# Building the convolution's diagonal stacks in place on GpSimd in every step, instead of storing them once and reading them back

### What does this kernel compute?

```python
D_MODEL = 1024; BATCH = 8; SEQ = 4096; DEPTH = 4; DEC_BATCH = 32; DEC_SEQ = 32
D_INNER = 2048; CONV_WIDTH = 31; CONV_HIST = 30
...
def conv_mixer(a, hist, w, b, ng, nb):
    # a (B,T,E) GLU output, hist (B,CONV_HIST,E); causal depthwise conv then LayerNorm and swish.
    h = jnp.concatenate([hist.astype(a.dtype), a], axis=1)   # (B, 30+T, E)
    y = lax.conv_general_dilated(h, w[:, None, :], window_strides=(1,), padding='VALID',
                                 dimension_numbers=('NWC', 'WIO', 'NWC'),
                                 feature_group_count=D_INNER) + b
    y = jax.nn.silu(layernorm(y, ng, nb))
    return y, h[:, -CONV_HIST:]
...
        elif kind == 1:
            p = h @ conv_in_w[j]                                   # (B,T,3E)
            a, gl, z = p[..., :D_INNER], p[..., D_INNER:2 * D_INNER], p[..., 2 * D_INNER:]
            y, st = conv_mixer(a * jax.nn.sigmoid(gl), conv_hist[j], conv_w[j], conv_b[j],
                               conv_norm_g[j], conv_norm_b[j])
            out = (y * jax.nn.silu(z)) @ conv_out_w[j]
```

### What was edited?

The stack is no longer stored to or read from DRAM: the array `dgq`, its 16 stores and its 128 loads are gone. In each step of the conv layer GpSimd multiplies the tile's tap weights by the identity straight into `wdt`, which has three buffers instead of two, two steps ahead of `taps` instead of one.

```diff
+NWD = 3
...
-    wdt = sb("wdt", [128, 2, 1024], BF16)
+    wdt = sb("wdt", [128, NWD, 1024], BF16)
...
-    def gen_dg(ct):
-        hf = ct % 2
-        wc = par[:, P_CONVW + ct * 32:P_CONVW + ct * 32 + 32]
-        S.add("pool", lambda e, hf=hf, wc=wc: e.tensor_tensor(
-            out=dgs[:, hf * 1024:(hf + 1) * 1024].rearrange("p (a b) -> p a b", b=32),
...
-        S.add("sp", lambda e, ct=ct, hf=hf: [e.dma_start(out=dgq[ct], in_=dgs[:, hf * 1024:(hf + 1) * 1024])],
-              reads=[("dgs", hf)], writes=[("dgq", ct)], dkey=("dgs", hf))
...
-            if g == 0 and l == 0:
-                for m in range(4):
-                    gen_dg(4 * gq + m)
...
-        def load_wd(ct):
-            w2 = ct % 2
-            S.add("sp", lambda e, w2=w2, ct=ct: [e.dma_start(out=wdt[:, w2, :], in_=dgq[ct])],
-                  reads=[("dgq", ct)], writes=[("wdt", w2)], dkey=("wdt", w2))
+        def gen_wd(ct):
+            w2 = ct % NWD
+            wc = par[:, P_CONVW + ct * 32:P_CONVW + ct * 32 + 32]
+            S.add("pool", lambda e, w2=w2, wc=wc: e.tensor_tensor(
+                out=wdt[:, w2, :].rearrange("p (a b) -> p a b", b=32),
+                in0=wc.unsqueeze(2).broadcast_to([128, 32, 32]),
+                in1=bc[:, B_IDENT:B_IDENT + 32].unsqueeze(1).broadcast_to([128, 32, 32]), op=ALU.mult),
+                reads=[], writes=[("wdt", w2)])
...
         def taps(ct):
             b = ct % NASH
-            w2 = ct % 2
+            w2 = ct % NWD
...
-            if 0 <= st - 2 < 16:
-                load_wd(st - 2)
+            if 0 <= st - 1 < 16:
+                gen_wd(st - 1)
             if 0 <= st - 3 < 16:
                 taps(st - 3)
```

More of the change, by code:

```diff
@@ L114, in build_program @@
     wq = dram("wq", [NCH, 128, 2048], BF16, "Internal")
-    dgq = dram("dgq", [16, 128, 1024], BF16, "Internal")
     asc = dram("asc", [16, 128, CPAD + SEQ], BF16, "Internal")
@@ L159, in build_program @@
     stg2d = stg[:, :, :].rearrange("p a b -> p (a b)")
-    dgs = vraw[:, :].bitcast(BF16)
     vrawB = ym2d[:, 0:4096].bitcast(F32)
@@ L320, in outproj @@
                 reads=[*PK(tile), XK(G, m)], writes=[XK(G, m)])
-    def gen_dg(ct):
-        hf = ct % 2
-        wc = par[:, P_CONVW + ct * 32:P_CONVW + ct * 32 + 32]
-        S.add("pool", lambda e, hf=hf, wc=wc: e.tensor_tensor(
-            out=dgs[:, hf * 1024:(hf + 1) * 1024].rearrange("p (a b) -> p a b", b=32),
-            in0=wc.unsqueeze(2).broadcast_to([128, 32, 32]),
-            in1=bc[:, B_IDENT:B_IDENT + 32].unsqueeze(1).broadcast_to([128, 32, 32]), op=ALU.mult),
-            reads=[], writes=[("dgs", hf)])
-        S.add("sp", lambda e, ct=ct, hf=hf: [e.dma_start(out=dgq[ct], in_=dgs[:, hf * 1024:(hf + 1) * 1024])],
-              reads=[("dgs", hf)], writes=[("dgq", ct)], dkey=("dgs", hf))
     def pool_layer(G, g, gbase, cbase, j, l, skip_norm=False, pre_out=None):
```

### Where does the old version spend its time?

The page is one execution under the profiler, slowest core; times in us unless marked ns, Lnnn a source line. Parts: engine busy times, 40 slices in busy tenths (PEclk is TensorE's granted clock), DMA queues, the critical chain, the costliest instruction groups (busy, mean ns, idle before and its releaser), DMA issues.

```text
span 5604.6 us, 91104 instructions; the slowest of 8 cores (5568.9 to 5604.6 us)
## 1 busy us (share of the span) xinstructions
PE 4316.9 (77%) x31392; PEld 2672.7 (48%) x31392; DVE 2389.9 (43%) x4036; ACT 1490.5 (27%) x2782; POOL 768.2 (14%) x1184
## 2 busy tenths in 40 slices
PE   3555667677888788987888678886798777997787
PEld 2434545333446566632436457632445546753343
DVE  2412415424465153643455234551636335462445
ACT  2323445213222142213122132221322122221322
POOL 3200112001111021201112021200121011210110
PEclk8877889888999889998999889998899888998898
DMA  6665577454343624445344643447244453445442
GB/s 202 241 181 163 179 282 273 143 142 134 127 135 120 159 63 148 135 135 144 112 145 137 129 111 104 130 129 169 92 155 132 115 124 95 140 142 137 127 125 94
DMA packets 348337, 805.57 MB, mean 144 GB/s; under 512 B 88816, under 2 KB 174192, under 8 KB 332144
## 3 DMA queue, kind: packets, MB, share of 16 engines
q1 hardware_dynamic: 330608, 736.82, 45.1%
q10 hardware_dynamic: 17280, 62.92, 2.7%
HBM read 692.70 MB, written 106.90 MB: 143 GB/s over the span
## 4 chain that ended last, share of the span: by engine, by line
PE 49%; DVE 16%; DMA 13%; ACT 7%; issue 7%; SPq 5%; POOL 2%; ACTq 0%; DVEq 0%; POOLq 0%
PE ps L246 36%; DMA stg<-wst 6%; DMA wdt<-dgq 6%; PE ps L526 3%; PE ps L258 3%; SPq L508 2%; PE ps L679 2%; ACT slots L215 2%; DVE rs L294 2%; DVE sA L375 2%; PE ps L310 2%; DVE sB L380 2%; DVE sA L384 2%; SPq L511 1%; DVE dbuf L400 1%
## 5 line engine op out<-in xcount | busy, mean ns | idle before, releaser
L246 PE MATMUL ps<-h,slots 128*128 128x272 bf16 (+1 forms) x13056 | 2064.7, 319 | 250.6 <-ACT seqb L365 90.3
L246 PEld LDWEIGHTS ps<-h,slots 128*128 128x128 bf16 x13056 | 1291.0, 100 | 999.2 <-issue 323.5
L246 PE MATMUL ps<-ym,slots 128*128 128x272 bf16 (+1 forms) x5376 | 809.3, 313 | 2.2 <-DVE x L318 2.2
L246 PEld LDWEIGHTS ps<-ym,slots 128*128 128x128 bf16 x5376 | 526.2, 98 | 279.5 <-issue 3.0
L526 PE MATMUL ps<-ym,wdt 128*32 128x276 bf16 (+2 forms) x6144 | 343.2, 388 | 362.0 <-DMA wdt<-dgq 361.5
L526 PEld LDWEIGHTS ps<-ym,wdt 128*32 128x32 bf16 x6144 | 203.2, 116 | 485.7 <-issue 436.8
L365 ACT ACTIVATE seqb<-ps 128x272 f32<-128x272 f32 (+3 forms) x512 | 172.4, 391 | 766.4 <-PE ps L246 239.4
L633 POOL TENSOR_TENSOR ym<-big,t 128x512 bf16<-128x512 f32 x192 | 206.3, 1099 | 1236.5 <-ACT big L625 1233.7
L369 POOL COPY pool_hp<-seqb 128x15 f32<-128x15 f32 x256 | 152.2, 594 | 1458.3 <-ACT seqb L365 1458.3
L679 PE MATMUL ps<-slots,h 128*128 128x256 bf16 (+1 forms) x2304 | 279.5, 287 | 91.8 <-DVE h L296 91.8
L469 DVE TENSOR_TENSOR agb<-ps,t 128x272 bf16<-128x272 f32 (+3 forms) x256 | 99.0, 429 | 582.6 <-ACT t L456 582.6
(11 more groups left out here) (92 smaller groups left out, 3755.9 us busy)
## 6 DMA issues: line engine op xcount, KB each, us to landing
slots<-wq SPq DMA_DIRECT2D x840, 512.0 KB, 3.7
stg<-wst SPq DMA_DIRECT2D x120, 1024.0 KB, 7.9
ym<-asc SPq DMA_DIRECT2D x512, 129.8 KB, 3.9
wq<-slots ACTq DMA_DIRECT2D x120, 512.0 KB, 7.6
wdt<-dgq SPq DMA_DIRECT2D x128, 256.0 KB, 4.9
asc<-agb SPq DMA_DIRECT2D x128, 128.0 KB, 2.7
yT<-big SPq DMA_DIRECT2D x64, 256.0 KB, 2.3
x<-xT SPq DMA_DIRECT2D x32, 256.0 KB, 6.0
```

The lines of the kernel that those rows point to most:

```text
L246: inst = e.matmul(psap(tile, bi, n), lhsT=lhs_fn(k), rhs=rhs_fn(k, c0, n), start=(k == 0), stop=(k == nk - 1))
```

### What were the times without the change?

| what | value |
|---|---|
| time, median of 3 runs | 5573.23 us (5571.89 to 5597.72) |
| time of the profiled execution | 5606.45 us |
| span of its slowest core | 5604.6 us |
| TensorE matmul busy | 4316.9 us (77%) |
| VectorE, ScalarE, GpSimd busy | 2389.9, 1490.5, 768.2 us |
| mean granted TensorE clock, slowest core | 0.887 |
| DMA moved | 805.57 MB, 144 GB/s |
| chain that ended last: TensorE, VectorE, DMA, SP queue | 49%, 16%, 13%, 5% |
| of it DMA wdt<-dgq | 6% |
| 1190 to 1260 us (conv, second group): DMA share, GB/s | 0.77, 191 |

### What was predicted before the run?

The prediction took TensorE's waits for the stack's load in the convolution stage as the bound: 270 us of waits plus 50 us of faster taps, 320 us off 5573, gives about 5255 us, range 5170 to 5380.

### What happened to the run time?

The kernel now needs 5.3% less time.

| what | before | changed |
|---|---|---|
| time | 5573.23 us, median | 5275.07 and 5316.96 us |
| ratio | 1 | 0.9472, 95% interval 0.9365 to 0.9578 |
| span of core 3 in the profiled execution | 5582.2 us | 5255.4 us |

The change made the kernel faster: the ratio sets the mean of these two executions, 5296.0 us, against the mean of four of the kernel before, 5591.4 us.

The account below looks back on a forecast made before the run.

Parts of the forecast that it names:

- the taps waited for a stack: Convolution stage: 361.5 us of TensorE's idle time before tap matmuls ends with the stack's landing, issued one step before use.
- 270 us of gaps gone: Convolution stage: of 361.5 us of TensorE waits on the stack, 270 us were expected to go.
- 50 us of faster tap matmuls: Convolution stage: tap matmuls at 1.91 instead of 2.68 us per tile would save 99 us, of which 50 was taken.
- the 99 us: Convolution stage: saving if all 128 tiles' taps ran in 1.91 us instead of 2.68 us.
- the read-back next in line: Convolution stage: read-back arrives last, 8.3 us against 11.8 us of two steps; slack about 3 us odd groups, 1 us even.
- waits to stay in the last four steps: Convolution stage: the rest of 361.5 us beyond 270 stays in the last four steps, group 0 and even groups.
- strongest objection: Convolution stage: crowded DMA delays read-backs, an equal wait on them replaces the stack's, GpSimd writes slow gating; 5600 us; slower 0.02.
- GpSimd's work hides: Convolution stage: GpSimd, nearly idle, builds a stack in 2.1 us two steps ahead, hidden behind a step.
- main term: Convolution stage: 270 us of waits gone plus 50 us of faster taps, 320 us off 5573.
- a lead of two steps: Convolution stage: GpSimd builds each stack in 2.1 us two steps ahead, so the building hides behind a step.

### Why was the prediction right?

A *stack* below is the set of diagonal matrices that the tap matmuls of one channel tile use; the *convolution stage* is the stretch of a group from its first projection of the convolution to its last tap matmul; the *read-back* (`ym<-asc`) is the transfer that brings a gated tile back in its shifted layout.

- **The main cause.** The kernel got faster chiefly because TensorE no longer waits for a stack to arrive by DMA. The forecast said that the taps waited for a stack whose load was issued one step before its use, behind other transfers of an in-order queue, and that building it on GpSimd would take that wait away. This is what happened. On one core the waits for the stack fell from 348.4 us to none, and the eight convolution stages from 1312.5 to 1020.5 us, 292.0 of the 326.8 us that the span lost. The wait needed both a late issue and a slow landing: reading the stack back as before, but two steps ahead into three buffers, gained 213.7 us of the stages with 134.5 us of the wait left, and building it on GpSimd with the old lead of one step and the old two buffers gained 296.5 us. The shares of the two therefore can't be told apart by adding. Whether the load's bytes or its place in the queue left those 134.5 us stays open.
- **The sum in the stage.** The forecast counted 270 us of gaps gone and 50 us of faster tap matmuls, 320 in all. Measured on that core: idle time before the taps 350.8 to 97.1 us, 253.7 gone, and tap matmuls 336.0 to 276.9 us, 59.1 gone, together 312.8. The other matmuls of the stages took 17.5 us less as well, which the forecast did not count. Against that, the waits of the first group's mean matmuls (those that sum a tile for the LayerNorm) for ScalarE, which also converts weights as they land in that group, grew from 37.5 to 75.8 us, which it did not count either; that group's stage gained only 13.6 us. That leaves the 292.0.
- **The clock.** That the tap matmuls would run faster without the gap is seen in the granted clock of the fourth group's stage, 0.86 before and 0.96 after. On the slowest core of the kernel before, in the second group, a tile's taps after a gap of 4.01 us took 3.44 us, and the next tile's, without one, 1.91 us. The views of these two stretches give a granted clock of 0.56, near the lower of its two levels (1.2 of 2.4 GHz), and 1.00 (the three last numbers are clock, DMA share and GB/s):

```profile
1284.40:1288.00 3.60, 3.56 (x33) 1.39 (x34) 0.00 (x0) 0.00 (x0) 0.00 (x0) 0.56 0.88 140
1288.00:1293.50 5.50, 5.50 (x50) 2.28 (x49) 1.44 (x2) 1.12 (x2) 0.00 (x0) 1.00 0.60 224
```

Not every gap did this. After one of 3.45 us in the same stage the taps took 1.91 us:

```profile
1269.11 1.91 PE L526 MATMUL ps<-ym,wdt 128*32 128x512 bf16 x32 [3.45 <-DMA wdt<-dgq]
```

The forecast took half of the 99 us that it would have been if every tile's taps had become fast, and 59.1 us came.
- **What comes last next.** The forecast put the read-back next in line, and expected waits to stay in the last four steps, in the first group and in the even groups, which carry the sample positions. The remaining 92.7 us of waits on read-backs lie almost so: 52.2 us before the last four of a stage's sixteen tiles, 31.9 us before the other tiles of the even groups, and 8.6 us before the other tiles of the odd ones. Its strongest objection, that crowded transfers would put the same wait on the read-back, is real but small: in the fourth group's stage the DMA share rose from 0.68 to 0.79 and the read-back's landing from 4.1 to 5.3 us, yet TensorE waited 8.0 us for it there, against 40.5 us for the stack before.
- **What the forecast left out, first.** It gave the removed stores of the stacks no value. In the first layer each store had made the sync queue wait for GpSimd, 95.8 us in 16 waits, with the weights' loads behind it. The layer went from 301.9 to 233.3 us. With the stacks built there again but not stored it took 236.0 us, so the stores and not the building were the cost.
- **What it left out, second.** It held that GpSimd's work hides because GpSimd is nearly idle in the stage. It does hide there, but the first three stacks of each convolution have nothing to wait for and are built in the pool layer before, where they stretch VectorE's sums from 0.70 to 2.2 us and more, on the path that feeds TensorE. TensorE's waits for the pooled tiles grew from 73.3 to 112.2 us (7.6 us of these in the first layer), and the stretches between convolutions by 34.0 us over seven groups. With the first stack held back until the first gated tile these waits were 74.4 us, the stretches returned to 2932.1 us (2935.1 before) and the kernel took 5224.64 to 5228.9 us.
- **Why the number came out.** 292.0 + 68.6 - 34.0 is 326.6 us, against 320 forecast. The size of the main term was right to a tenth. That the total came closer than that is luck: two terms that the forecast left out, the stores and the early stacks, came to 35 us together and covered the main term's shortfall of 28.
- **A detail that was not needed.** The forecast leaned on a lead of two steps. With one step and two buffers the kernel took 5261.48 to 5287.72 us, like the changed one.

### What carries over to other kernels?

When an engine waits for a transfer that carries the same small data every time, look first at how long before its use it is issued and at what stands ahead of it in its queue; an earlier issue into one more buffer brought most of the gain here (213.7 of 292.0 us), and making the data on an idle engine brought all of it, even without the earlier issue (296.5 us). In an in-order queue a store whose source is not ready holds back the loads behind it (95.8 us of waits here, and 66 us of the layer's time), so count these waits before valuing a store at nothing. When work moves to an idle engine, ask when its first instances can start: an operation without a wait runs as early as its engine's order allows, here in the layer before, beside operations that it slowed.

### What did the runs show of the hardware?

Building a stack on GpSimd, from inputs in SBUF, slowed some VectorE operations beside it and not others. Pooling sums with two SBUF inputs took 2.21 to 2.41 us beside a stack instead of 0.70, and the stacks became slower as well: three in a row took 6.99 us, against 5.64 us when nothing of that kind ran beside them. The operations of the convolution stage read PSUM and at most one input from SBUF, and this timeline of the changed kernel shows nothing of it:

```profile
2391.75 0.75 DVE L525 TENSOR_SCALAR big<-ps,par 128x512 f32<-128x512 f32 x1 [0.48 <-PE ps L515]
...
2391.79 1.91 POOL L484 TENSOR_TENSOR wdt<-par,bc 128x1024 bf16<-128x1024 f32 x1 [3.71 <-PE ps L515]
```

Both ran at their usual length side by side; the VectorE operation took 0.75 us in the kernel before too, with no stack built beside it. The Trainium skill states this in "SBUF — State Buffer", section "Who interferes with whom": a VectorE instruction with two SBUF inputs contends with a GpSimd instruction that reads SBUF, one with at most one SBUF input and outside the two-port modes does not. The trace agrees, with 2.21 us beside a stack in the first case and 0.75 us in the second.

The same transfers landed later where the DMA engines were busier. In the fourth group's convolution stage the median landing of the 256 KB stack was 5.1 us in the kernel before (DMA share 0.68) and 6.5 us with the load two steps ahead (0.85). The read-back's was 4.1 us before (0.68), 5.3 us in the changed kernel (0.79) and 5.4 us with the load two steps ahead (0.85). The order of the transfers differed too, so the share is not shown to be the only cause.
